# Stick-breaking values of a step in one visit of TensorE, behind two turn groups of the next iteration, with seven turned-weight buffers

## The edit

The values of each stick-breaking step but the last are done in one visit in the first slice of the next iteration, after the turns of that iteration's groups 0 and 1. The other steps keep the lag of two groups. Seven buffers hold turned weights instead of four, and a padding tile is smaller by the same 1,536 elements per partition. ScalarE finishes the output of such a step in the second slice, behind the copies of groups 2 and 3, instead of in the first.

```diff
-    RAW, RING, ZS, AT, LAG, POS = 6, 4, 4, 4, 2, 5
+    RAW, RING, ZS, AT, LAG, POS = 6, 4, 4, 7, 2, 5
...
+    def gathered(x):
+
+        return SB0 <= x < NSTEP - 1
+
+    values_at = {}
+    for x in range(NSTEP):
+        for g in range(len(groups(x))):
+            if gathered(x):
+                values_at.setdefault((x + 1, 0), []).append(grp0[x] + g)
+            else:
+                y, j = owner[grp0[x] + g + LAG] if grp0[x] + g + LAG < len(owner) else (NSTEP, grp0[x] + g + LAG - len(owner))
+                values_at.setdefault((y, [j in slots for slots in SLICES].index(True)), []).append(grp0[x] + g)
...
-        pad = sbuf("pad", [P, 1792])
+        pad = sbuf("pad", [P, 256])
...
-                    if 0 <= i - 1 and s == 0:
+                    if 0 <= i - 1 and s == (1 if gathered(i - 1) else 0):
                         output(i - 1)
...
-                    for j in turned_now:
-                        if grp0[i] + j >= LAG:
-                            values(grp0[i] + j - LAG)
-                    for j in slots:
-                        if i == NSTEP and j < LAG:
-                            values(len(owner) - LAG + j)
+                    for G in values_at.get((i, s), ()):
+                        values(G)
```

## The program it belongs to

```python
z = jnp.einsum('bqhd,bkhd->bhqk', q, k) * (SB_HEAD_DIM ** -0.5)
causal = k_pos[None, :] < q_pos[:, None]
log_keep = jnp.where(causal, jax.nn.log_sigmoid(-z), 0.0)
after = lax.cumsum(log_keep, axis=3, reverse=True) - log_keep
a = jnp.where(causal, jnp.exp(jax.nn.log_sigmoid(z) + after), 0.0)
o = jnp.einsum('bhqk,bkhd->bqhd', a, v)
```

## Where the time went without the edit

| | |
|---|---|
| measured time, median | 1407.98 us |
| span of the profiled execution | 1402.7 us |
| that execution on the page | 23799 instructions |
| PE busy | 1360.7 us, 97% |
| DVE busy | 1001.4 us, 71% |
| ACT busy | 624.0 us, 44% |
| stick-breaking values on PE (L1793), first and last start | 434.5 and 575.1 us |
| PE, DVE, ACT busy from 500 to 530 us | 30.00, 26.75, 24.63 us |
| PE, DVE, ACT busy from 530 to 560 us | 29.17, 29.85, 21.55 us |

### One profiled run, no edit

One profiled execution on the slowest core, in us unless ns is written; L12 is line 12 of the kernel. 1 busy time (PEld: TensorE's weight loads), 2 busy tenths in 40 slices (PEclk: granted clock), 3 DMA queues, 4 the chain that ended last, 5 costly groups with the idle time before them and its releaser, 6 DMA issues.

```text
span 1402.7 us, 23799 instructions
## 1 busy us (share of the span) xinstructions
PE 1360.7 (97%) x9152; PEld 1193.2 (85%) x9152; DVE 1001.4 (71%) x1317; ACT 624.0 (44%) x1112; POOL 453.8 (32%) x416
## 2 busy tenths in 40 slices
PE   7999999989999999999799999999999999999997
PEld 5778888768888777788689999999999998788886
DVE  6896858698868999766686776665766666754466
ACT  7634333288887887333442132232132232533343
POOL 2133331200010000111274454454454454644343
PEclk9999999999999999999999999999999999999999
DMA  7265542464444454433134443444442448854554
GB/s 256 71 213 191 203 158 74 146 185 135 126 128 122 143 140 137 150 136 107 53 121 155 164 157 110 144 145 155 166 155 109 147 171 290 293 180 165 164 181 172
DMA packets 172200, 218.05 MB, mean 155 GB/s; under 512 B 19836, under 2 KB 110328, under 8 KB 170680
## 3 DMA queue, kind: packets, MB, share of 16 engines
q1 hardware_dynamic: 163416, 193.13, 42.3%
q0 software_dynamic: 3840, 12.58, 2.9%
q10 hardware_dynamic: 4832, 10.82, 2.1%
HBM read 152.98 MB, written 63.50 MB: 154 GB/s over the span
## 4 chain that ended last, share of the span: by engine, by line
PE 47%; DMA 1%; DVE 1%; issue 1%; SPq 0%; ACT 0%; POOL 0%; ACTq 0%; DVEq 0%
PE ps_feed L2985 11%; PE ps_feed L2986 11%; PE ps_feed L2987 11%; PE ps_feed L3016 4%; PE ps_feed L3015 4%; PE ps_feed L3014 4%; PE ps_feed L3030 1%; PE ps_feed L3031 1%; DMA aux<-in_w_down 0%; DMA s_dram<-blocks 0%; DVE parts_early L2853 0%; SPq L2558 0%; DVE blocks L2832 0%; DVE blocks L2831 0%; SPq L2540 0%
## 5 line engine op out<-in xcount | busy, mean ns | idle before, releaser
L792 PE MATMUL ps_proj<-shared 128*128 128x512 f32 x224 | 90.1, 402 | 2.2 <-DVE shared L546 1.3
L2666 ACT COPY aux<-ps_feed 128x544 f32<-128x544 f32 x22 | 13.5, 615 | 170.3 <-PE ps_feed L2987 170.3
L794 PE MATMUL ps_proj<-shared 128*128 128x512 f32 x224 | 88.1, 393 | 0.0
L793 PE MATMUL ps_proj<-shared 128*128 128x512 f32 x224 | 88.0, 393 | 0.0
L2616 POOL TENSOR_TENSOR ring_more<-staging,ring_more 128x512 fp32r<-128x512 f32 x45 | 69.5, 1549 | 56.5 <-ACT ring_more L2652 56.4
L2616 POOL TENSOR_TENSOR shared<-staging,shared 128x512 fp32r<-128x512 f32 x41 | 60.0, 1467 | 83.4 <-ACT shared L2652 83.4
L1431 ACT COPY aT<-ps_aT 128x512 f32<-128x512 f32 (+2 forms) x168 | 81.1, 525 | 9.8 <-PE ps_aT L1760 8.9
L1760 PE MATMUL ps_aT<-ident,z 128*128 128x128 f32 (+1 forms) x568 | 83.2, 279 | 1.9 <-DVE z L1603 1.7
L2880 DVE TENSOR_TENSOR blocks<-ps_feed,blocks 128x512 f32<-128x512 f32 x56 | 36.0, 682 | 66.1 <-PE ps_feed L3016 66.1
L1603 DVE TENSOR_TENSOR_SCAN z<-z,near 128x1024 f32<-128x1024 f32 (+7 forms) x64 | 81.4, 1335 | 0.0
L2985 PE MATMUL ps_feed<-shared,ring_more 128*128 128x272 f32 x264 | 76.6, 290 | 2.0 <-issue 2.0
(11 more groups left out here) (372 smaller groups left out, 4524.4 us busy)
## 6 DMA issues: line engine op xcount, KB each, us to landing
staging<-s_dram SPq DMA_DIRECT2D x50, 256.0 KB, 4.4
staging<-in_w_gate SPq DMA_DIRECT2D x11, 1024.0 KB, 7.8
blocks<-in_w_up SPq DMA_DIRECT2D x11, 1024.0 KB, 5.4
blocks<-in_w_down SPq DMA_DIRECT2D x11, 1024.0 KB, 9.7
t_dram<-blocks SPq DMA_DIRECT2D x11, 1024.0 KB, 3.9
s_dram<-blocks SPq DMA_DIRECT2D x11, 1024.0 KB, 5.2
w_raw<-in_w_in SPq DMA_DIRECT2D x10, 1024.0 KB, 6.9
staging<-in_cache_sb_v POOLq DMA_DIRECT2D x31, 256.0 KB, 3.1
```

The costliest lines, as they stand in the source:

```text
L792: nc.tensor.matmul(res, a_hi[:, k, cols], b_hi[:, k], start=start, stop=False)
L793: nc.tensor.matmul(res, a_hi[:, k, cols], b_lo[:, k], start=False, stop=False)
L794: return nc.tensor.matmul(res, a_lo[:, k, cols], b_hi[:, k], start=False, stop=(k == HK - 1))
```

## On the chip

The edit cost 0.67% of the run time.

| | before | after |
|---|---|---|
| measured time, median | 1407.74 us | 1417.58 us |
| span of the profiled execution | 1402.7 us | 1414.4 us |
| PE busy on the page | 1360.7 us | 1356.5 us |
| stick-breaking stretch, from the start of the last values matmul of the first attention kind to the first matmul of the output projection | 432.0 to 575.3: 143.3 us | 433.5 to 586.7: 153.2 us |

The kernel became slower: 1.0067 times the time before, with a 95% interval of 1.0056 to 1.0078, 9.8 us by the medians. The time before is the median of 5 runs now, where 1407.98 us was that of 3. The stretch grew by 9.9 us, so as far as the two traces show all of the loss lies there. The stretch began 1.5 us later, but it began anywhere between 432.0 and 436.1 us in the traces of this case, whether the kernel had the change or not.

The account below looks back on a forecast made before the run. The prediction took a TensorE-ScalarE loop to bound most stick-breaking iterations: about 11 lose 1.20 us each, 13 us; two lose perhaps 0.5 us each, the last three regain about 1 us. Together some 13 us more: 1421 us, range 1411 to 1429.

Parts of the forecast that it names:

- The main cause: Stick-breaking stretch: the change closes a longer TensorE-ScalarE loop through last copy, second turn, whole visit, scores and sigmoids; 8.43 us.
- The length of the loop: Stick-breaking iteration: 3.12 us from visit to first sigmoids, 4.82 us to last copy's end, 0.49 us second turn; 8.43 us.
- The loss per iteration: About 11 stick-breaking iterations scoring prompt rows and preparing keys each take 1.20 us more: 13 us.
- The first, which scores sample rows: Three stick-breaking iterations scoring sample rows have more TensorE work within the loop and stay about even.
- The two iterations without preparation: Stick-breaking iterations without key preparation, where VectorE is nearly full, lose perhaps 0.5 us each.
- The last three: Last three stick-breaking iterations have no scores and win back about 1 us.
- The work saved: TensorE's visits to the values: two entries fewer, some 0.25 us each, save at most 0.5 us of an iteration.
- The moved output: ScalarE's output, moved into the chain from first sigmoids to last copy, adds 0.63 us to the loop.
- The other side: ScalarE runs far enough ahead; 19 steps each save two entries of 0.15 to 0.25 us: 1401 us; chance of faster 0.11.

## Review

### Why the prediction was right, and where its sum was too large

**The main cause, as forecast.** The time went up because the change closed a loop between TensorE and ScalarE. With two PSUM buffers for turned groups, the second turn of an iteration waits for the last copy of the iteration before. On ScalarE that copy stands behind the sigmoids of scores; those scores stand on TensorE behind the long visit to the values; and the visit stands behind that second turn. Turns waited 15.2 us for copies in the kernel after, some 13.2 us of it before second turns, and not at all in the same stretch of the kernel before. With a third buffer for turned groups, and the order of values, scores and sigmoids unchanged, these waits were gone and the kernel took 1405.0 us instead of 1417.6 us; the same buffer in the kernel before left it at 1407.5 us.

**The length of the loop: right, with two small misses that cancel.** It was forecast at 8.43 us, and the iteration of that kind takes 8.48 us from visit to visit. From the visit to the first sigmoids pass 3.17 us (forecast 3.12), from there to the end of the last copy 4.61 us (forecast 4.82). From that end to the next visit pass 0.70 us: 0.14 us until the second turn starts and 0.56 us for the turn, where only the turn was counted, with 0.49 us.

**The loss per iteration: the step that failed.** The forecast took 1.20 us for each of about 11 iterations that score prompt rows and prepare keys, 13 us. These eleven lost 8.5 us. The iteration that the sum was priced on, 7.23 us, was the quickest of the eleven in the kernel before; their mean was 7.52 us, and 8.30 us after. Visits to the values mark the iterations (in the kernel before, the first slice's own); these lines, with the visits at 507.82 and 515.05 us before and at 513.75 and 522.23 us after, mark five successive iterations, first of before, then of after:

```profile
499.53 0.88 PE L1793 MATMUL ps_o<-aT,v 128*64 128x128 f32 x12
...
522.42 0.88 PE L1793 MATMUL ps_o<-aT,v 128*64 128x128 f32 x12
...
530.14 1.06 PE L1789 MATMUL ps_o<-aT,v 128*64 128x64 f32 x24
...
537.82 0.88 PE L1793 MATMUL ps_o<-aT,v 128*64 128x128 f32 x12
```

```profile
505.55 2.19 PE L1806 MATMUL ps_o<-aT,v 128*64 128x128 f32 x36
...
530.67 2.19 PE L1806 MATMUL ps_o<-aT,v 128*64 128x128 f32 x36
...
538.95 2.35 PE L1802 MATMUL ps_o<-aT,v 128*64 128x64 f32 x68
...
547.01 2.19 PE L1806 MATMUL ps_o<-aT,v 128*64 128x128 f32 x36
```

They took 8.29, 7.23, 7.37, 7.72 and 7.68 us before, and 8.20, 8.48, 8.44, 8.28 and 8.06 us after. After, all five lie within 0.42 us. Before, TensorE stood idle for only 1.9 us of the whole stretch, so its own work set them apart. The last four lost 1.25, 1.07, 0.56 and 0.38 us, 3.3 us where four times 1.20 us were counted. The first, which scores sample rows, stayed about even, as forecast; so did the other two of its kind.

The rest of the sum came out nearer. The two iterations without preparation lost 1.1 and 0.3 us (forecast 0.5 each). The last three, with the end of the stretch, took 1.0 us longer, and the part ahead of the first gathered visit 0.6 us less; but 24 matmuls and two entries passed from the latter to the former, some 1.6 us by the cost of a visit worked out below. By that estimate the last three won back 0.6 us (forecast 1), and the part ahead of the first visit, which the forecast left out, lost 1.0 us. Together this is the 9.9 us of the stretch.

**The work saved: right in size, hidden.** Two entries fewer were to save at most 0.5 us of an iteration. In the kernel before, the three visits start at 507.82, 511.06 and 513.01 us, and each ends where the next work starts:

```profile
508.62 0.51 PE L1740 MATMUL ps_z<-shared 64*128 64x512 f32 x2
...
512.09 0.39 PE L1740 MATMUL ps_z<-shared 64*128 64x256 f32 x2
...
513.01 0.66 PE L1793 MATMUL ps_o<-aT,v 128*64 128x128 f32 x8
513.60 0.66 PE L1706 MATMUL ps_z<-ident,staging 128*128 128x128 f32 x4
```

The three take 0.80 + 1.03 + 0.59 = 2.42 us, and the one visit takes 2.12 us (513.75 to 515.87 us in the trace after): 0.30 us less, 5.7 us over 19 steps. TensorE's busy time in the stretch fell by 5.4 us. The Trainium skill, TensorEngine Tiling (Array Packing), Key Properties, says that a change of tiling mode drains TensorE. This case's trace agrees in so far as visits (128x64 tiles), which come between turns (128x128) and scores (64x128) or turns, carry such a fixed cost, 0.15 us for each visit that went away; no run here separates a drain from other costs of an entry. With the wait taken away by the third buffer, 2.8 us of the saving reached the time. In that run TensorE waited 6.6 us for VectorE's scans, against 1.7 us before; that VectorE holds back the rest is read from the trace and was not tested.

**The moved output.** It was counted as 0.63 us of the loop. Putting it back into the first slice alone took the changed kernel from 1417.6 to 1410.7 us, 6.9 us. The traces of these two kernels put it at about 0.5 us (0.41 to 0.51) in each of twelve iterations, not 0.63 us in eleven. In the loop the output takes 0.51 us from its start to that of the next work on ScalarE (519.53 to 520.04 us in the trace after); 0.63 us is its length to its own end, which the next work overlaps. Moving it in the kernel before, with seven buffers and the smaller padding but without the gathering, cost nothing beyond the noise (1408.0 us against 1407.8 us). So the two parts don't add: the output is free while the loop has slack, and costs time when the gathered visit has used the slack up. The gathering with the output in its old place cost 2.9 us.

**The other side.** That ScalarE would run far enough ahead and the time fall to 1401 us did not come about: in the iteration of 8.48 us ScalarE waited 2.14 us for scores, so it had no lead to live on. With the third buffer the time fell to 1405.0 us with no engine made faster. A faster ScalarE was not tried; the output taken out of the loop shows that less work for ScalarE within it shortens the iteration too.

### What to carry to other kernels

An engine that is busy without a gap is not the only limit. Before work is moved in a software pipeline, follow one buffer round the loop, from its release on one engine to the work on another that leads back to it, and add the durations from start to start. Here the longer of that loop and of TensorE's own work was a good guide to the length of an iteration. Price every kind of iteration, not the quickest one alone. Seven SBUF buffers gave the gathered groups room, but two PSUM buffers in front of them still set how far the turns could run ahead.

### What was not expected of the hardware

Little. That the two parts of the change did not add, 0.2 us (within the noise) for the moved output in one order and 6.9 us in the other, comes from the order, as the two runs show. The cost of an entry was steady: a visit of 8, 12, 16 or 36 matmuls took 0.59, 0.80, 1.03 and 2.12 us, within 0.02 us of 0.15 us plus 0.055 us for each matmul.
